# The first chunk's V ahead of half the convolution gates, and the channel norm's factor by logarithm and exponential

### Which function is being tuned?

```python
h = rmsnorm(x, norm_g)
cv_a, cv_b, cv_gate, fq, fk, fv, f_logit, fox_gate, mq, mem_gate = jnp.split(h @ w_in, SPLITS, axis=-1)
u = cv_a * sigmoid(cv_b)
u = causal_depthwise_conv(u, conv_w, conv_b)              # 31 taps, 512 channels
u = silu(layernorm(u, conv_ln_g, conv_ln_b))              # the channel norm
y_conv = (u @ w_conv_pw) * silu(cv_gate)                  # the pointwise product, the gate
y_fox = fox_attention(fq, fk, fv, log_sigmoid(f_logit + b_f)) * silu(fox_gate)
y_mem = memory_attention(mq, mk, mv) * silu(mem_gate)
x = x + concatenate([y_conv, y_fox, y_mem]) @ w_out
return rmsnorm(x, final_g)                                # x is (1, 8192, 2048)
```

### Which lines change?

All of V of chunk 0 moves from the second phase into the first: behind the first four gate products and ahead of the last four and the pointwise product. Its bodies become functions. VectorE's subtractions and multiplications of the channel norm (slots U) stand one by one between V's evictions, and the scalings of `wk` move from among the q and pointwise products to V and the last gates. The factor (var + eps)^-0.5 was a square root on ScalarE and a reciprocal on VectorE; now it is Ln and Exp with scale -0.5 on ScalarE, behind the first two gate products. The memsets of V fill only the column of ones.

```diff
+SLOTS[0] = [s for s in SLOTS[0] if s[0] != "V"]
...
-                if r < 7:
-                    oslots.append(("CV", 110 + 2 * r, 112 + 2 * r))
+                if 110 + 2 * r < 124:
+                    oslots.append(("CV", 110 + 2 * r, min(110 + 2 * (r + 1), 124)))
                 if r == 6:
                     oslots.append(("RS",))
                 if r == 8:
                     oslots += [("LA",), ("LS",)]
-                if r in (9, 11):
+                if r == 9:
                     for qc in range(2):
-                        put("lm" if r == 9 else "lq", None, 0, qc)
-                if r in (13, 14):
-                    oslots.append(("SR", r - 13))
-                if r >= 12:
-                    oslots.append(("FK", fk))
-                    fk += 1
-            for i in range(8):
-                if 1 <= i < 5:
+                        put("lm", None, 0, qc)
+                if r == 11:
+                    for qc in range(2):
+                        put("lq", None, 0, qc)
+            for i in range(4):
+                if i >= 1:
                     for j in (2 * i - 2, 2 * i - 1):
                         put("ymt", None, j, 0)
-                put("g", 20 + i // 4, i // 2 % 2, i % 2)
+                put("g", 20, i // 2 % 2, i % 2)
+                if i < 2:
+                    oslots.append(("SR", i))
+            for j in (6, 7):
+                put("ymt", None, j, 0)
+            for n in range(12):
+                oslots.append(("V0", n // 3, n % 3))
+                if n % 3 < 2:
+                    oslots.append(("U", 2 * (n // 3) + n % 3))
                 oslots.append(("FK", fk))
                 fk += 1
-                if i < 4:
-                    oslots.append(("U", i))
-                if 1 <= i < 5:
-                    oslots.append(("US", i - 1))
+                if n % 3 == 2:
+                    oslots.append(("US", n // 3))
+            for i in range(4, 8):
+                put("g", 21, i // 2 % 2, i % 2)
+                oslots.append(("FK", fk))
+                fk += 1
             for i in range(8):
                 put("pw", None, i // 2, i % 2)
-                if i % 2 == 1:
-                    oslots.append(("FK", fk))
-                    fk += 1
             assert fk == 16
...
+                    elif slot[0] == "V0":
+                        v_waits(e, 0, slot[1], slot[2])
+                        for part in range(8):
+                            v_products(e, 0, slot[1], slot[2], part)
...
                         if k == 8:
-                            e.wait_ge(s_lv, 12)
+                            e.wait_ge(s_lv, 10)
...
-                        e.activation(out=rstd[:, sl], in_=rstd[:, sl], func=AF.Sqrt, bias=cst[:, 0:1], scale=1.0).then_inc(s_lrt, 1)
+                        e.activation(out=rstd[:, sl], in_=rstd[:, sl], func=AF.Ln, bias=cst[:, 0:1], scale=1.0).then_inc(s_lrt, 1)
+                        e.wait_ge(s_lrt, 2 * qc + 1)
+                        e.activation(out=rstd[:, sl], in_=rstd[:, sl], func=AF.Exp, scale=-0.5).then_inc(s_lrt, 1)
...
-                        e.wait_ge(s_lv, 6 + 2 * ct)
+                        e.wait_ge(s_lv, 4 + 2 * ct)
...
-                    elif slot[0] == "SR":
-                        qc = slot[1]
-                        sl = slice(qc * 512, (qc + 1) * 512)
-                        e.wait_ge(s_lrt, qc + 1)
-                        lv.inc(e.reciprocal(out=rstd[:, sl], in_=rstd[:, sl]))
                     elif slot[0] == "U":
-                        ct = slot[1]
-                        if ct == 0:
-                            e.wait_ge(s_lv, 4)
+                        ct, scaled = slot[1] // 2, slot[1] % 2 == 1
+                        if not scaled:
                             e.wait_ge(s_lsq, 4)
-                        n = lv.inc(e.tensor_tensor(out=acc[:, ct, :], in0=acc[:, ct, :], in1=mean[:], op=ALU.subtract))
-                        e.wait_ge(s_lv, n)
-                        lv.inc(e.tensor_tensor(out=acc[:, ct, :], in0=acc[:, ct, :], in1=rstd[:], op=ALU.mult))
+                            lv.inc(e.tensor_tensor(out=acc[:, ct, :], in0=acc[:, ct, :], in1=mean[:], op=ALU.subtract))
+                        else:
+                            e.wait_ge(s_lrt, 4)
+                            e.wait_ge(s_lv, 3 + 2 * ct)
+                            lv.inc(e.tensor_tensor(out=acc[:, ct, :], in0=acc[:, ct, :], in1=rstd[:], op=ALU.mult))
+                    elif slot[0] == "V0":
+                        v_evict(e, 0, slot[1], slot[2])
...
+            def v_waits(e, n, i, cg):
+
+                gi = GI[("V", n, i, cg)]
+                if i == 0 and cg == 0:
+                    e.wait_ge(d_xT[n % 2], 32 * (n // 2 + 1))
+                    if n == 0:
+                        e.wait_ge(s_fdA, 16)
+                        e.wait_ge(s_wf, 1)
+                if gi >= 2:
+                    e.wait_ge(s_ev, gi - 1)
+                if (i, cg) == (3, 1) and n >= 3 and n % 2 == 1:
+                    e.wait_ge(s_yev, (n - 3) // 2 + 1)
+
+            def v_products(e, n, i, cg, part):
+
+                gi = GI[("V", n, i, cg)]
+                c0, w = VG[cg]
+                for k in (2 * part, 2 * part + 1):
+                    inst = e.matmul(out=pm[gi % 2][:, 0:w], lhsT=xT[n % 2][:, k, i * 128:(i + 1) * 128], rhs=wv[:, k, c0:c0 + w],
+                                    start=(k == 0), stop=(k == 15))
+                if part == 7:
+                    inst.then_inc(s_mm, 1)
+
+            def v_evict(e, n, i, cg):
+
+                gi = GI[("V", n, i, cg)]
+                c0, w = VG[cg]
+                if i == 0 and cg == 0:
+                    e.wait_ge(s_rstd, n + 1)
+                    if n < 2:
+                        e.wait_ge(s_init, 2 * n + 1)
+                    if n == 0:
+                        e.wait_ge(d_const, 16 * 5)
+                e.wait_ge(s_mm, gi + 1)
+                r_ = rstd4[:, n, i:i + 1]
+                if cg == 2:
+                    e.scalar_tensor_tensor(out=zc[:, i, :], in0=pm[gi % 2][:, 256:264], scalar=r_, in1=bf_rep[:],
+                                           op0=ALU.mult, op1=ALU.add).then_inc(s_z, 1)
+                nh = min(w, 384 if cg < 2 else 256) // 128
+                e.tensor_scalar_mul(out=V[n % 2][:, i, 3 * cg:3 * cg + nh, 0:128],
+                                    in0=pm[gi % 2][:, 0:nh * 128].rearrange("p (h d) -> p h d", d=128), scalar1=r_).then_inc(s_ev, 1)
...
-                e.memset(V[0][:], 1.0).then_inc(s_init, 1)
+                e.memset(V[0][:, :, :, 128:129], 1.0).then_inc(s_init, 1)
                 e.wait_ge(s_omm, NACC)
-                e.memset(V[1][:], 1.0).then_inc(s_init, 1)
+                e.memset(V[1][:, :, :, 128:129], 1.0).then_inc(s_init, 1)
```

More of the change, by code:

```diff
@@ L891, in p2_vector @@
                         e.wait_ge(*ev_of[max(m for m, a in enumerate(accs) if a[:2] == ("a", 1))])
-                        if slot[2] >= 110:
+                        if slot[2] > 31:
                             e.wait_ge(*ev_of[nacc("a") - 1])
@@ L1082, in p4_tensor @@
                             _, i, cg, part = slot
-                            gi = GI[("V", n, i, cg)]
-                            c0, w = VG[cg]
                             if part == 0:
[L1086 to L1099, removed]
+                                v_waits(e, n, i, cg)
+                            v_products(e, n, i, cg, part)
                         elif slot[0] == "K":
@@ L1240, in p4_vector @@
                         if slot[0] == "V" and slot[3] == 7:
[L1241 to L1257, removed]
+                            v_evict(e, n, slot[1], slot[2])
                         elif slot[0] == "K" and slot[2] == 7:
```

### What did one profiled run look like?

The page is one execution under the profiler, slowest core; times in us unless marked ns, Lnnn a source line. Parts: engine busy times, 40 slices in busy tenths (PEclk is TensorE's granted clock), DMA queues, the critical chain, the costliest instruction groups (busy, mean ns, idle before and its releaser), DMA issues.

```text
span 1631.7 us, 33033 instructions; the slowest of 8 cores (1621.4 to 1631.7 us)
## 1 busy us (share of the span) xinstructions
PE 1601.3 (98%) x10984; PEld 968.8 (59%) x10984; DVE 760.2 (47%) x1825; ACT 935.4 (57%) x1862; POOL 65.1 (4%) x101
## 2 busy tenths in 40 slices
PE   7999999999999999999999999999999999999997
PEld 4565884455656565656565656656565665665443
DVE  5399997522434343334333434343343343343444
ACT  6543343624868686868686867666464654622432
POOL 1001100120000000000000000000000000001000
PEclk9999999999999999999999999999999999999999
DMA  9999965685605060606061524425062351739442
GB/s 244 224 180 210 200 158 91 146 204 138 141 10 134 14 149 14 143 14 149 21 150 22 142 43 114 68 95 130 27 162 47 109 129 44 143 55 210 172 150 83
DMA packets 51572, 190.89 MB, mean 117 GB/s; under 512 B 8018, under 2 KB 12754, under 8 KB 44114
## 3 DMA queue, kind: packets, MB, share of 16 engines
q0 software_dynamic: 13792, 65.54, 25.4%
q1 hardware_dynamic: 33028, 118.51, 23.4%
q10 hardware_dynamic: 4592, 4.72, 0.9%
HBM read 241.70 MB, written 12.58 MB: 156 GB/s over the span
## 4 chain that ended last, share of the span: by engine, by line
PE 86%; DMA 9%; ACT 2%; issue 2%; DVE 1%; POOL 0%; SPq 0%; ACTq 0%; DVEq 0%; POOLq 0%
PE pm L1110 25%; PE pm L1096 23%; PE pmm L712 8%; PE pO L1144 8%; PE pS L1131 7%; PE pm L1162 6%; PE pmm L706 5%; DMA xp<-x_all 4%; DMA wv<-w_out 2%; DMA wb<-w_pack 2%; DMA xp<-w_in 1%; PE pmm L715 1%; DMA xb<-x_own 1%; ACT P L1228 1%; ACT xp L266 1%
## 5 line engine op out<-in xcount | busy, mean ns | idle before, releaser
L1096 PE MATMUL pm<-wv,xT 128*128 128x384 bf16 (+1 forms) x3072 | 515.5, 309 | 0.0
L1110 PE MATMUL pm<-xT,wk 128*128 128x512 bf16 x2048 | 505.8, 379 | 0.0
L1225 ACT ACTIVATE P<-pS,bdg,rstd 128x128 bf16<-128x128 f32 x512 | 233.3, 456 | 279.3 <-PE pS L1131 194.8
L1096 PEld LDWEIGHTS pm<-wv,xT 128*128 128x128 bf16 x3072 | 285.6, 98 | 116.9
L1110 PEld LDWEIGHTS pm<-xT,wk 128*128 128x128 bf16 x2048 | 184.6, 98 | 148.4
L1228 ACT ACTIVATE P<-pS,bnd,rstd 128x384 bf16<-128x384 f32 (+2 forms) x448 | 264.6, 591 | 0.0
L1144 PEld LDWEIGHTS pO<-V,P 128*128 128x128 bf16 x2304 | 189.2, 98 | 121.6 <-issue 7.4
L1144 PE MATMUL pO<-V,P 128*128 128x129 bf16 x2304 | 256.7, 221 | 1.0 <-DVE P L1323 0.7
L1131 PE MATMUL pS<-qT,KT 128*128 128x384 bf16 (+3 forms) x768 | 250.2, 326 | 4.7 <-ACT P L1228 3.9
L1231 ACT ACTIVATE P<-pS,bnd,rstd 128x384 bf16<-128x384 f32 (+2 forms) x256 | 170.0, 672 | 90.4 <-PE pS L1131 78.6
L1262 DVE CAST KT<-pm 128x512 bf16<-128x512 f32 x128 | 88.5, 691 | 234.8 <-PE pm L1110 234.7
(11 more groups left out here) (151 smaller groups left out, 890.0 us busy)
## 6 DMA issues: line engine op xcount, KB each, us to landing
xp<-x_all SPq DMA_DIRECT2D x128, 512.0 KB, 4.9
xT<-x_t POOLq DMA_DIRECT2D x32, 1024.0 KB, 11.7
wb<-w_pack POOLq DMA_DIRECT2D x44, 512.0 KB, 16.1
xp<-w_in SPq DMA_DIRECT2D x32, 512.0 KB, 8.2
xb<-x_own SPq DMA_DIRECT2D x8, 1024.0 KB, 12.7
xo<-x_own SPq DMA_DIRECT2D x8, 1024.0 KB, 6.4
out<-obuf SPq DMA_DIRECT2D x15, 512.0 KB, 2.7
wv<-w_out POOLq DMA_DIRECT2D x8, 512.0 KB, 20.7
```

The lines of the kernel that those rows point to most:

```text
L1096: inst = e.matmul(out=pm[gi % 2][:, 0:w], lhsT=x_[:, k, i * 128:(i + 1) * 128], rhs=wv[:, k, c0:c0 + w], start=(k == 0), stop=(k == 15))
L1110: inst = e.matmul(out=pm[gi % 2][:], lhsT=wk[:, k, h * 128:(h + 1) * 128], rhs=x_[:, k, :], start=(k == 0), stop=(k == 15))
L1225: inst = e.activation(out=P[t % NPB][:, 0:128], in_=pS[t % 2][:, 0:128], func=AF.Exp, bias=bdg[c % 2][:, kt, h:h + 1], scale=r_)
```

### How fast was the old version?

| what | value |
|---|---|
| time, median of 3 runs (lowest to highest) | 1633.56 us (1632.27 to 1665.12) |
| the profiled execution, slowest core (core 1) | span 1631.7 us |
| spans of the eight cores in it | 1621.4 to 1631.7 us, granted clock 0.998 to 0.999 |
| TensorE busy | 1601.3 us (98%) |
| VectorE, ScalarE busy | 760.2 us, 935.4 us |
| the chain that ended last | PE 86%, DMA 9%, ACT 2%, issue 2% |

### What was predicted before the run?

The prediction took TensorE to bound the kernel where the change acts. From 1633.6 us it took off 0.6 saved and added 2 for the shared DMA engines, giving 1635 us, range 1631 to 1641.

### Did it help?

Change in run time: +0.77%.

| | before | after |
|---|---|---|
| time, median | 1632.47 us | 1645.59 us |
| ratio, 95% interval | | 1.0077 [1.0064, 1.0089] |
| span of the slowest core in the profiled execution | 1631.7 us (core 1) | 1645.0 us (core 3) |
| spans of the eight cores | 1621.4 to 1631.7 us | 1629.4 to 1645.0 us |

The changed kernel is 0.8% slower, some 13 us, where 1631 to 1641 us was forecast. In some executions the cores of one die ran at a lower granted clock (the changed kernel once took 1749.6 us so); the medians include such executions, the ratios do not.

What follows compares the result with a forecast made beforehand.

Steps and rivals of the forecast that it cites:

- TensorE bounds, and at most 0.57 us can be saved: From 299 to 344 us TensorE is busy 44.43 of 45 us; its one wait, 0.57 us, is the most saved.
- Two further table loads of 1.28 us fit under gate products of 3.5 us: Between the gates, the logarithm's two added ScalarE table loads, 1.28 us each, fit under gate products of 3.5 us.
- They share the DMA engines with the pieces of x_all; I allow 2 us for that: Second chunk's x loads, issued about 379 us, share DMA engines with x_all pieces; factor needed about 402; 2 us allowed.
- They are in time by 3 to 10 us: Second chunk's x loads, issued about 379 us, land at 390 to 396, 3 to 10 us before V at 399.51.

### Why was the prediction wrong?

**The main cause of the 13 us.** V of the first chunk moved ahead of the last gates and of the pointwise product, so that the pointwise product ends just before K instead of 28 us earlier. The second chunk's x goes into the buffer that the pointwise product's result leaves, so its loads moved from 354 to 380 us. There they run beside the pieces of x_all whose squares give the second chunk's norm factor. A piece of 512 KB landed in 15.2 us (median) instead of 5.4, ScalarE stood 13.3 us before one square, and the exponentials of the attention are behind those squares in its order. TensorE waited 2.5 and then 7.3 us on the slowest core. Two runs show that this is the cause: with nothing but that load delayed, the old kernel took 1642.6 us against 1632.6; with that load replaced by a constant, the changed kernel took 1636.2 us, of which 1.3 us or more came from writing the constant. The waits at the transposes, below, are most of the rest, 2 us.

**"TensorE bounds, and at most 0.57 us can be saved"** was right as a bound. That wait for the last memory outputs is gone.

**"Two further table loads of 1.28 us fit under gate products of 3.5 us" failed.** The order was not looked at, and the count was short: from 299 to 344 us the kernel after has five table loads where the kernel before had two. ScalarE does gate eviction, table load, logarithm, exponential, two copies of the memory outputs, table load and next gate eviction in one sequence. TensorE has four banks for gates and transposes, and each second transpose needs the bank that such a copy empties. This stretch of the kernel after, core 3, shows it (ScalarE, then TensorE):

```profile
309.84 0.60 ACT L809 ACTIVATE gconv<-pmm 128x512 bf16<-128x512 f32 x1
310.46 1.28 ACT L787 ACT_TABLE_LOAD   x1
311.75 0.72 ACT L787 ACTIVATE rstd<-rstd,cst 128x512 f32<-128x512 f32 x1
312.56 0.63 ACT L789 ACTIVATE rstd<-rstd 128x512 f32<-128x512 f32 x1
313.10 1.05 ACT L826 COPY ymT<-pmm 128x512 bf16<-128x512 bf16 x2
314.17 1.28 ACT L809 ACT_TABLE_LOAD   x1
...
313.81 0.38 PE L697 MATMUL pmm<-ident,ymem 128*128 128x128 bf16 x4 [1.22 <-ACT ymT L826]
```

It happened twice, 1.22 and 1.30 us, so this term was +2.5 us and not 0; net of the 0.57 saved it cost 2 us. K of the first chunk began 2.1 us later than in the kernel before, in the mean of the eight cores. Logarithm and exponential share a table (no load stands between them), Silu needs another. The Trainium skill says so in "ScalarE: Activation LUTs", section "Table sets: the hidden batching unit": activations are to be batched by table set, and ln and exp have one in common. The trace agrees. With the factor among the q products, where the trace shows no table load beside it, both waits were gone and the kernel took 1641.05 us.

**"They share the DMA engines with the pieces of x_all; I allow 2 us for that" is the step that cost the forecast.** That the two meet, and the time of issue (379 us), were right (379.9 us in the trace). The size was wrong, and it was a guess where the rows had an answer; what TensorE would then wait for was named wrongly too. The prediction looked at the second chunk's factor, needed at about 402 us. The waits ended with the exponentials of the attention, which stand behind the same squares. In the kernel before, the third chunk's load already ran beside pieces of x_all. DMA issues from 400 to 425 us there:

```profile
xT<-x_t POOLq DMA_DIRECT2D x2, 1024.0 KB, 15.8
xp<-x_all SPq DMA_DIRECT2D x4, 512.0 KB, 10.3
```

A piece beside such a load took 10.3 us there, and 5.4 us without one. The slack was there to read as well. In the kernel before, the second chunk's factor was finished at 397.8 us, and ScalarE then stood idle until the first scores came:

```profile
400.64 0.46 ACT L1225 ACTIVATE P<-pS,bdg,rstd 128x128 bf16<-128x128 f32 x1 [2.86 <-PE pS L1131]
```

One piece that lands 4.9 us later uses up these 2.86 us and costs 2 us, by this estimate; further late pieces come on top. In the changed kernel the last square ahead of the exponentials ended at 404.0 us instead of 395.5. The second chunk took 14.3 us more on the slowest core of the changed kernel (99.07 us) than on that of the kernel before (84.78 us), and not 2. The spans of these two cores account for it: K began 1.0 us later (372.54 against 371.52), the second chunk took 14.3 us more, and what followed took 2.0 us less, which makes 13.3 us, 1645.0 against 1631.7.

**"They are in time by 3 to 10 us"**, of the second chunk's x itself, failed too, at a small cost. Its slower load took 20.1 us on the slowest core, where 16.5 us was called the worst, and was there just before V began. On four other cores TensorE waited 0.2 to 0.6 us for it.

**Three things go with the size of the term, and none was in the prediction.**
- The pieces come through a ring of three buffers. A piece is fetched only when the square of the piece three before it is done, so a late piece makes later ones late too. This is read from the program; no run varied the ring.
- The third chunk's load is issued at 401 us, among those late pieces. Held back until later, it gave 5 us back (1640.28 us) and TensorE's second wait (7.3 us) was gone, with the first (2.5 us) still there.
- TensorE comes back slowly from such waits. Stretches of the kernel after on core 3, columns as before (length, busy of PE, PEld, DVE, ACT, POOL, granted clock, DMA share, GB/s):

```profile
408.00:410.00 2.00, 2.00 (x9) 0.96 (x7) 0.00 (x0) 0.00 (x0) 0.00 (x0) 0.50 0.79 135
412.00:418.00 6.00, 0.00 (x0) 0.00 (x0) 0.01 (x1) 1.61 (x4) 0.00 (x0) 0.65 0.89 186
418.00:420.00 2.00, 1.41 (x7) 0.94 (x8) 0.21 (x1) 1.84 (x3) 0.00 (x0) 0.50 1.08 270
422.00:424.00 2.00, 2.00 (x11) 1.31 (x10) 0.88 (x2) 0.69 (x1) 0.00 (x0) 0.50 0.74 301
424.00:426.00 2.00, 2.00 (x20) 1.51 (x19) 0.62 (x2) 1.60 (x2) 0.00 (x0) 1.00 0.03 12
```

Behind the wait of 7.25 us, from 418 to 424 us, the granted clock is 0.50, 1.2 GHz, with 11 matmuls in 2 us where there are 20 once it is 2.4 GHz. Of the 14.3 us on this core 9.8 us are waits; the other 4.5 us fit the stretches at half clock here and from 408 to 410 us, which no run separated from the waits.

**What is not settled.** That load and pieces meet is shown; where they meet is not. The DMA engines' busy share is 0.99 from 380 to 400 us, at 186 GB/s, against 0.62 at 167 GB/s in the kernel before, which speaks for the engines themselves. The Trainium skill, "DMA: Bandwidth & Descriptors", section "Queues, rings and completion order", says that each DMA engine takes turns between the queues that have work for it, packet by packet. The shares in this trace, 48.9% for the loads' queue and 26.4% for the pieces', agree that the pieces don't go first. No run kept the engines apart from the memory behind them.

### What carries over to other kernels?

When work is moved past a point at which a buffer comes free, write down which transfers start at that point and what else uses the DMA engines at their new time. Compare their whole time to landing with the slack of whoever shares the engines, not only with their own deadline. A wait on a DMA that is already in the trace and ends a few microseconds before it would matter (here 5 us of wait, 3 us of slack) is the first thing that such a move breaks. And a function of another table set put between two evictions costs a table load before and one behind, in the order in which TensorE's banks come free; sums of busy time don't show it.

### What did the runs show of the hardware that was not expected?

While GpSimd filled 128x4096 bf16 elements twice (380.52 to 387.49), three small operations of VectorE ran until 387.51. This was in the changed kernel with the second chunk's loads of x replaced by this filling, core 1:

```profile
380.52 6.97 POOL L1121 MEMSET xT<- 128x4096 bf16 x2
...
382.44 0.23 DVE L1297 COPY zs<-pm 128x64 f32<-128x64 f32 x1 [1.40 <-PE pm L1166]
382.76 4.75 DVE L1300 COPY suf<-zs 128x8 f32<-128x8 f32 x1
...
382.96 4.56 DVE L1303 TENSOR_TENSOR suf<-zs 128x8 f32<-128x8 f32 x1
```

In the kernel after, the same copy of eight columns takes 0.17 us. The copy from PSUM at 382.44, just before and also beside the memset, took its usual 0.23 us, so the memset does not hold back every operation of VectorE. On core 3 of the same run the three operations ended at 384.5 us, with the first of the two fillings (380.93 to 384.42), and three later ones waited out the second.
